# Attention stages: two PSUM banks for transposes in turn instead of three, two for slim scores instead of one

## The chip, the cores and the metric

One core of one Trainium2 chip. The metric is device time in microseconds (us) of one execution, as the median of several runs. The engines are TensorE (PE; its weight loads are listed apart as PEld), VectorE (DVE), ScalarE (ACT), GpSimd (POOL) and the DMA queue of SyncE (SP). Each runs its own instructions in program order, and they meet only in semaphores.

## What is computed

Two transformer layers over 1024 new frames and over 8 running streams of 16 frames, in float32, 16 heads of 64 channels. The first layer's attention ("fox") is causal with a forget bias, the second ("band") sees its own chunk and eight chunks of 64 frames before it. Each layer adds a SwiGLU. What matters here is the attention of one head; the rest of the network (projections, SwiGLU, norms) is left out:

```python
def fox_attention_prompt(q, k, v, logf):
    cum = jnp.transpose(jnp.cumsum(logf, axis=1), (0, 2, 1))
    def block(i):                                    # 128 queries
        s = jnp.einsum('bqhd,bkhd->bhqk', qb, k).astype(jnp.float32) * scale
        s = s + cq[..., :, None] - cum[..., None, :]
        s = jnp.where(key_pos[None, :] <= qpos[:, None], s, NEG_INF)
        p = jax.nn.softmax(s, axis=-1).astype(v.dtype)
        return jnp.einsum('bhqk,bkhd->bqhd', p, v)
    ...
def band_attention_prompt(q, k, v, rel_bias):
    ...
        s = jnp.einsum('bqhd,bkhd->bhqk', qs, ks).astype(jnp.float32) * scale + bias
        p = jax.nn.softmax(s, axis=-1).astype(vs.dtype)
        return jnp.einsum('bhqk,bkhd->bqhd', p, vs)
```

## The kernel before

Matmuls take float32 split in a high and a low part, to keep precision. The program runs stage after stage: projections, fox attention, output product, SwiGLU, projections, band attention, output product, SwiGLU. The change lies in `attention_block`, which runs twice, as "fox" and as "band".

A stage handles 8 pairs of heads, one after another; the middle pairs are iterations of one loop (`pairs_loop`). A pair is 18 units `n` (`order`): for each of two heads, nine query tiles of 128 rows, in the order 3, 7, 2, 6, 1, 5, 0, 4, S (`head_order`). S holds the rows of the 8 streams. The places of even number in a head (3, 2, 1, 0, S) are the slim tiles: at most 512 score columns, one PSUM bank. The others (7, 6, 5, 4) are wide and have two banks.

For each unit PE computes scores into PSUM (`score`, L1187), DVE takes the row maximum and moves biased scores to SBUF (`maximum`, L1120; its instruction is L1137), ACT makes the exponentials (L1084), DVE the inverse of the row sum (L1118), and POOL normalises (L987). Then PE transposes the probabilities 128 x 128 at a time into PSUM (`turn`, L1227; instruction L1238). A chunk `c` is up to four transposes that fill one PSUM bank. A fox head has 11 chunks and a band head 10. For each chunk ACT copies the bank out, rounded (the high part, L1091), DVE subtracts that from the bank (the low part, L1143), and PE multiplies both parts with the values (`values`, L1242; L1265). ACT and DVE add the halves of the result (L1097, L1160).

PSUM has 8 banks: one for slim scores, two for wide scores, three for transposes (`tp`, chunk `c` uses bank `c % TPS`), two for results. Two lines guard their reuse:

```python
    wait(pe, max_done, p * U + before + 1)              # score: bank free when an earlier unit's maximum is done
    wait(pe, tl_done, p * C + through_before(tp_of, c))  # turn: bank free when an earlier chunk's low part is done
```

The order of each engine's work is set by a table of ticks. Scores of unit `n` stand at tick 5n, a chunk's transposes at least 4 ticks after those of the chunk before, and the rest at fixed lags: maximum 1 tick after its score, high part 2 and low part 5 ticks after its transposes, values 13. Each engine writes its instructions in order of ticks. Ticks are not times: an engine runs on until a semaphore stops it.

In the band stage POOL also widens a bias (`band_bias`, L1021; L1025) per head, which waits for DMAs. SP loads the keys, queries and bias of the next pair's first head, then the next pair's values (`load_values`, L968; L971), which wait until POOL has split all values of this pair (L1008), and then the keys, queries and bias of the next pair's second head (`load_head`, L944; L948).

Of the kernel before, what the change touches and what calls it, by code (L numbers as in the profile page):

```python
# [20 lines left out]
P = 128  # L21
# [8 lines left out]
STREAMS = 8  # L30
# [8 lines left out]
WC = 512  # L39
# [10 lines left out]
def f32(ap):  # L50
    return ap.bitcast(F32)


def wait(eng, sem, count):


    if isinstance(count, int) and count <= 0:
        return
    eng.wait_ge(sem, count)
# [688 lines left out]
def attention_block(nc, name, ident, ks_d, qh_d, ql_d, v_parts, att, negcum=None, toep=None):  # L748
# [15 lines left out]
    fox = negcum is not None  # L764
    S = QT

    def width(i):
        return 2 if i == S else (i + 1 if fox else min(i, BAND_TILES) + 1)
# [7 lines left out]
    HU = len(head_order)  # L776
    U = len(order)
# [26 lines left out]
    C = len(chunks)  # L804
# [5 lines left out]
    last_of_head = [(hh + 1) * HU - 1 for hh in (0, 1)]  # L810
# [16 lines left out]
    def after(ticks, lag):  # L827
        return [t + lag for t in ticks]


    OPS, TPS, PARTS = 2, 3, 5 if fox else 6
    tp_of = [c % TPS for c in range(C)]
    if C % TPS == 1:
        tp_of[C - 1] = 1
    part_of, parts_used = [], 0
    for c, (g, _) in enumerate(chunks):
        if groups[g][1] == (S,):
# [20 lines left out]
    with Phase(nc, name) as ph:  # L858
        vraw = ph.sb("vraw", [P, KT, P])
        ks = [ph.sb(f"ks{i}", [P, KT * P], F32R) for i in range(2)]  # L860
# [13 lines left out]
        qs = [ph.sb(f"qs{i}", [P, STREAMS, 2, NEW], F32R) for i in range(2)]  # L874
# [12 lines left out]
            tnew = [ph.sb(f"tnew{i}", [P, NEW]) for i in range(2)]  # L887
            NB = 3

        sc = [ph.ps("sc_slim", [P, WC]), ph.ps("sc_wide", [P, 2 * WC])]  # L890
        tp = ph.ps("tp", [P, TPS, WC])
        op = ph.ps("op", [P, OPS, WC])

# [13 lines left out]
        def settle(eng, which="pool"):  # L907

            eng.sem_inc(waited[which], 1)

        def slot_of(n):
            return pr[order[n][1]]

        def bank_of(n):

            place = n % HU % 2
            before = n - 2 if n % HU > 1 else n - 1 if place == 0 else n - 3
            return sc[place], before

        def turned_view(c):  # L920
            src = tp[:, tp_of[c], 0:columns(c)]
            return src if part_of[c] != "own" else src.rearrange("p (b n) -> p b n", n=NEW)

        def part_view(part, c):
            return part[part_of[c]] if part_of[c] == "own" else part[part_of[c]][:, 0:columns(c)]

        def due(p, first, tick, ticks):

            for x, t in enumerate(ticks):
                if t == tick:  # L930
                    yield x, p
                elif t == tick + T and not first:
                    yield x, p - 1

        def pairs_loop(eng, steps):
            steps(0, range(T), True)
            with eng.Fori(1, PAIRS) as p:
                steps(p, range(T), False)
            steps(PAIRS - 1, range(T, out_at[-1] + 1), False)

        with nc.Block() as block:
# [172 lines left out]
            @block.vector  # L1114
            def _(dve):
                def inverse(p, n):
                    dve.wait_ge(exp_done, p * U + n + 1)
                    dve.reciprocal(inv[:, n:n + 1], rowsum[:, n:n + 1]).then_inc(inv_done, 1)  # L1118

                def maximum(p, n):  # L1120
                    hh, i = order[n]
                    w, s = width(i) * P, slot_of(n)
                    dve.wait_ge(qk_done, p * U + n + 1)
                    if fox:
                        if n in first_of_head:
                            dve.wait_ge(b_loaded[hh], (p + 1) * 16 * NB)
                        b = sbias[hh][:] if i == S else ncb[hh][:, 0:w]
                    else:
                        if n in first_of_head:
                            dve.wait_ge(bias_done, (2 * p + hh + 1) * 3)  # L1130
                        b = sbias[hh][:] if i == S else toe[hh][:, TOEP - P - w:TOEP - P]

                    turned = last_chunk[group_of[(hh, i)]] + 1 - CH
                    wait(dve, t_done, p * C + turned)
                    if not isinstance(p, int):
                        settle(dve, "dve")
                    dve.tensor_tensor_reduce(out=s[:, 0:w], in0=bank_of(n)[0][:, 0:w], in1=b,  # L1137
                                             scale=-1.0, scalar=BIG, op0=ALU.add, op1=ALU.min,
                                             accum_out=mneg[:, n:n + 1]).then_inc(max_done, 1)

                def split(p, c):
                    dve.wait_ge(th_done, p * C + c + 1)
                    dve.tensor_tensor(part_view(low, c), turned_view(c), f32(part_view(high, c)),  # L1143
                                      ALU.subtract).then_inc(tl_done, 1)

                def whole(p, g):
                    hh, ts = groups[g]
                    dve.wait_ge(half_done, p * G + g + 1)
                    to = att[hh * HD:(hh + 1) * HD, bass.ds(p, 1), ts[0] * P:(ts[-1] + 1) * P]
                    to = to.rearrange("r o n -> r (o n)")  # L1150
                    if ts == (S,):

                        dve.tensor_tensor(whole_out[:], op[0:HD, g % OPS, 0:2 * P], half_out[g % OPS][:],
                                          ALU.add).then_inc(sum_done, 1)
                        dve.wait_ge(sum_done, p * 2 + hh + 1)
                        cols = whole_out[:].rearrange("r (b y q) -> r b y q", b=STREAMS, y=2)
                        dve.tensor_tensor(to.rearrange("r (b q) -> r b q", b=STREAMS), cols[:, :, 0, :],
                                          cols[:, :, 1, :], ALU.add).then_inc(o_done, 1)
                        return
                    dve.tensor_tensor(to, op[0:HD, g % OPS, 0:2 * P], half_out[g % OPS][:], ALU.add).then_inc(o_done, 1)  # L1160

                def cached_sum(p, hh):
                    dve.wait_ge(cs_done, p * 2 + hh + 1)

                    wait(dve, qk_done, p * U + first_of_head[hh])
                    dve.tensor_reduce(cs[:].rearrange("k (b q) -> k b q", b=STREAMS),
                                      sc[0][:, 2 * P:].rearrange("k (b y q) -> k b q y", b=STREAMS, y=2),
                                      axis=mybir.AxisListType.X, op=ALU.add).then_inc(csum_done, 1)

                def steps(p, ticks, first):  # L1170
                    for tick in ticks:
                        for c, pp in due(p, first, tick, after(turn_at, LOW)):
                            split(pp, c)
                        for n, pp in due(p, first, tick, after(score_at, NORM)):
                            inverse(pp, n)
                        for n, pp in due(p, first, tick, after(score_at, MAX)):
                            maximum(pp, n)
                        for hh, pp in due(p, first, tick, after(streams_at, SUM)):
                            cached_sum(pp, hh)
                        for g, pp in due(p, first, tick, out_at):  # L1180
                            whole(pp, g)

                pairs_loop(dve, steps)

            @block.tensor
            def _(pe):
# [28 lines left out]
                def cached_scores(p, hh):  # L1215

                    n = last_of_head[hh]
                    pe.wait_ge(qs_done, (2 * p + hh + 1) * 2)
                    wait(pe, max_done, p * U + bank_of(n)[1] + 1)
                    for b in range(STREAMS):  # L1220
                        keys = slice((QT + b) * P, (QT + b + 1) * P)
                        cols = slice(2 * P + b * 2 * NEW, 2 * P + (b + 1) * 2 * NEW)
                        last = pe.matmul(sc[0][:, cols], ks[hh][:, keys], qs[hh][:, b, :, :].rearrange("r y q -> r (y q)"),
                                         start=b == 0, stop=b == STREAMS - 1)
                    last.then_inc(cs_done, 1)

# [418 lines left out]
def build(nc, a, o):  # L1645
# [84 lines left out]
    with Phase(nc, "all") as al:  # L1730
# [38 lines left out]
        with Phase(nc, "att0") as at, Phase(nc, "dist") as dist:  # L1769
            att = at.sb("turned", [P, PAIRS, TOK])  # L1770
            attention_block(nc, "fox", ident, ks_d, qh_d, ql_d, parts(avp, cav, avs), att, negcum=negcum)
            dense_block(nc, "aout", h, ident, half, weights(a["w_a_out"][0]), ("add", "add"), turned_src=att,
                        aside=Distances(dist, a["rel_bias"][0], line, toep))
# [43 lines left out]
```

## Time and profile before

| | |
|---|---|
| median of 3 runs | 3244.25 us (3237.11 to 3246.1) |
| profiled execution: time, span | 3239.74 us, 3238.0 us |
| PE, DVE, ACT, POOL busy, share of the span | 96%, 41%, 33%, 12% |
| fox stage, PE's first to last instruction | about 407 to 689 us |
| band stage, PE's first to last instruction | about 2007 to 2264 us |

The span runs from the first to the last instruction of the profiled execution; its own time has 1.74 us around that. The two attention stages are the only ones in which DVE, ACT and POOL are busy at once: they are a sixth of the span. Inside them one pair of heads repeats almost to the nanosecond, so a single pair can be read for all.

### The profile page before, as it was taken

How to read it: one execution, taken by the hardware profiler on the slowest of the kernel's cores; microseconds unless marked ns; L12 is line 12 of the kernel's file. 1: busy time of each engine (PE TensorE's matmuls, PEld its weight loads, DVE VectorE, ACT ScalarE, POOL GpSimd, SP SyncE). 2: the span in 40 equal slices, each digit the busy share in tenths (PEclk: the TensorE clock that was granted, in tenths of full speed). 3: DMA queues.
4: the chain of work that ended last, by engine and by line, in shares of the span. 5: the costliest groups of instructions: out<-in, count | busy, mean ns of one | idle time of the engine just before them, and what ended most of it. 6: DMA issues, size and time to landing. Idle time of an engine off the chain costs nothing. (4 is left out here: it accounts for less than half of the span.)

```text
span 3238.0 us, 46523 instructions
## 1 busy us (share of the span) xinstructions
PE 3095.1 (96%) x15703; PEld 2599.1 (80%) x15703; DVE 1327.5 (41%) x2706; ACT 1052.7 (33%) x2269; POOL 390.3 (12%) x702
## 2 busy tenths in 40 slices
PE   8999699989999999999989998999999999999998
PEld 6877489977888888888878886888778888888887
DVE  3122179962533333333333221888333333333333
ACT  4233178851411211111133222787232111122112
POOL 0000056620000000000000001666000000000000
PEclk9999899999999999999999998999999999999999
DMA  4788165523311111111016875563121111111101
GB/s 147 203 227 239 50 230 211 182 101 107 142 55 50 40 50 39 39 39 39 0 66 185 251 206 171 190 236 128 52 85 40 39 39 39 39 39 39 54 24 59
DMA packets 317136, 337.58 MB, mean 104 GB/s; under 512 B 29008, under 2 KB 260448, under 8 KB 312816
## 3 DMA queue, kind: packets, MB, share of 16 engines
q1 hardware_dynamic: 317040, 336.31, 32.4%
q8 instruction: 59, 0.97, 0.1%
q14 instruction: 37, 0.30, 0.0%
HBM read 238.46 MB, written 111.54 MB: 108 GB/s over the span
## 5 line engine op out<-in xcount | busy, mean ns | idle before, releaser
L230 PE MATMUL ffn_gu<-ffn_gh,ffn_xh 128*128 128x512 f32 x1584 | 638.2, 403 | 0.0
L232 PE MATMUL ffn_gu<-ffn_gh,ffn_xl 128*128 128x512 f32 x1584 | 620.2, 392 | 0.0
L231 PE MATMUL ffn_gu<-ffn_gl,ffn_xh 128*128 128x512 f32 x1584 | 618.2, 390 | 0.0
L1512 DVE TENSOR_TENSOR all_h<-ffn_dn,all_h 128x1024 f32<-128x1024 f32 x198 | 242.5, 1225 | 354.0 <-PE ffn_dn L232 354.0
L1496 DVE TENSOR_TENSOR ffn_hid<-ffn_gu,ffn_gate 128x256 f32<-128x256 f32 x198 | 83.8, 423 | 723.3 <-ACT ffn_gate L1489 723.3
L232 PEld LDWEIGHTS ffn_gu<-ffn_gh,ffn_xl 128*128 128x128 f32 x1584 | 297.8, 188 | 66.4
L1489 ACT ACTIVATE ffn_gate<-ffn_gu 128x256 f32<-128x256 f32 x198 | 75.7, 382 | 834.5 <-PE ffn_gu L232 834.5
L231 PEld LDWEIGHTS ffn_gu<-ffn_gl,ffn_xh 128*128 128x128 f32 x1584 | 298.9, 189 | 57.5
L230 PEld LDWEIGHTS ffn_gu<-ffn_gh,ffn_xh 128*128 128x128 f32 x1584 | 298.2, 188 | 56.0
L230 PE MATMUL ffn_dn<-ffn_dh,ffn_hidh 128*128 128x512 f32 x792 | 308.3, 389 | 2.9 <-DVE ffn_hidl L1507 2.9
L232 PE MATMUL ffn_dn<-ffn_dh,ffn_hidl 128*128 128x512 f32 x792 | 308.7, 390 | 0.0
L231 PE MATMUL ffn_dn<-ffn_dl,ffn_hidh 128*128 128x512 f32 x792 | 308.1, 389 | 0.0
L1503 ACT ACTIVATE ffn_hidh<-ffn_tps 128x256 fp32r<-128x256 f32 x198 | 75.5, 381 | 437.8 <-PE ffn_tps L1467 437.8
L230 PEld LDWEIGHTS ffn_dn<-ffn_dh,ffn_hidh 128*128 128x128 f32 x792 | 148.7, 188 | 34.1 <-DVE ffn_hidl L1507 3.3
L230 PE MATMUL qkvw_acc<-qkvw_h,qkv_xh 128*128 128x512 f32 x432 | 174.5, 404 | 0.0
L232 PEld LDWEIGHTS ffn_dn<-ffn_dh,ffn_hidl 128*128 128x128 f32 x792 | 148.7, 188 | 30.9
L231 PEld LDWEIGHTS ffn_dn<-ffn_dl,ffn_hidh 128*128 128x128 f32 x792 | 148.7, 188 | 30.8
L230 PE MATMUL band_inw_acc<-band_inw_h,band_in_xh 128*128 128x512 f32 x432 | 172.9, 400 | 0.0
L232 PE MATMUL qkvw_acc<-qkvw_h,qkv_xl 128*128 128x512 f32 x432 | 170.5, 395 | 0.0
L231 PE MATMUL qkvw_acc<-qkvw_l,qkv_xh 128*128 128x512 f32 x432 | 170.2, 394 | 0.0
L232 PE MATMUL band_inw_acc<-band_inw_h,band_in_xl 128*128 128x512 f32 x432 | 169.4, 392 | 0.0
L231 PE MATMUL band_inw_acc<-band_inw_l,band_in_xh 128*128 128x512 f32 x432 | 168.8, 391 | 0.0
(257 smaller groups left out, 5417.1 us busy)
## 6 DMA issues: line engine op xcount, KB each, us to landing
ffn_graw<-in_w_gate_up SPq DMA_DIRECT2D x40, 1024.0 KB, 7.5
ffn_draw<-in_w_down SPq DMA_DIRECT2D x22, 1024.0 KB, 4.9
fox_ks<-k_split SPq DMA_DIRECT2D x16, 1088.0 KB, 5.6
band_ks<-k_split SPq DMA_DIRECT2D x16, 1088.0 KB, 5.7
qkvw_raw<-in_w_a_in SPq DMA_DIRECT2D x5, 2048.0 KB, 9.7
out<-qkvw_stage SPq DMA_DIRECT2D x36, 256.0 KB, 3.3
q_high<-qkvw_th SPq DMA_DIRECT2D x72, 128.0 KB, 2.4
q_low<-qkvw_tl SPq DMA_DIRECT2D x72, 128.0 KB, 2.4
```

Source lines behind the costliest of these rows:

```text
L230: pe.matmul(out, xh, wh, start=first, stop=False)
L231: pe.matmul(out, xh, wl, start=False, stop=False)
L232: return pe.matmul(out, xl, wh, start=False, stop=last)
L1489: act.activation(gate[:], gu[:, t % 2, 0:GW], ACT.Silu).then_inc(gate_ready, 1)
L1496: dve.tensor_tensor(hid[:], gu[:, t % 2, GW:2 * GW], gate[:], ALU.mult).then_inc(hid_ready, 1)
L1503: act.activation(hidh[:].rearrange("p c n -> p (c n)"), tps[:, 0:GW], ACT.Copy).then_inc(hidh_ready, 1)
L1512: dve.tensor_tensor(h[:, t, :], dn[:].rearrange("p a n -> p (a n)"), h[:, t, :], ALU.add).then_inc(dn_used, 1)
```

## The change

Of the three banks for transposes one is given to slim scores. `TPS` falls from 3 to 2, so that chunk `c` now waits for the low part of chunk `c - 2` and no longer of `c - 3`. Slim units take two banks in turn, so that a slim unit's score waits for the maximum of the slim unit two before it and no longer for the last one. The scores of the streams' cached keys, which lie in the bank of unit S, follow that bank. Wide units are as they were. Each engine issues the same instructions in the same order as before.

```diff
-    OPS, TPS, PARTS = 2, 3, 5 if fox else 6
+    OPS, TPS, PARTS = 2, 2, 5 if fox else 6
     tp_of = [c % TPS for c in range(C)]
-    if C % TPS == 1:
-        tp_of[C - 1] = 1
+    assert C % TPS == 0
...
-        sc = [ph.ps("sc_slim", [P, WC]), ph.ps("sc_wide", [P, 2 * WC])]
+        sc = [ph.ps("sc_slim0", [P, WC]), ph.ps("sc_slim1", [P, WC]), ph.ps("sc_wide", [P, 2 * WC])]
+        slims = [n for n in range(U) if n % HU % 2 == 0]
         tp = ph.ps("tp", [P, TPS, WC])
...
         def bank_of(n):
-            place = n % HU % 2
-            before = n - 2 if n % HU > 1 else n - 1 if place == 0 else n - 3
-            return sc[place], before
+            if n % HU % 2:
+                return sc[2], n - 2 if n % HU > 1 else n - 3
+            k = slims.index(n)
+            return sc[k % 2], slims[k - 2] - (U if k < 2 else 0)
...
-                                      sc[0][:, 2 * P:].rearrange("k (b y q) -> k b q y", b=STREAMS, y=2),
+                                      bank_of(last_of_head[hh])[0][:, 2 * P:].rearrange("k (b y q) -> k b q y", b=STREAMS, y=2),
...
-                        last = pe.matmul(sc[0][:, cols], ks[hh][:, keys], qs[hh][:, b, :, :].rearrange("r y q -> r (y q)"),
+                        last = pe.matmul(bank_of(n)[0][:, cols], ks[hh][:, keys], qs[hh][:, b, :, :].rearrange("r y q -> r (y q)"),
```

## Rows read from the trace of the kernel before

**Rows 1.** Busy time by stretch: start:end, length, then PE, PEld, DVE, ACT, POOL; last PEclk, DMA share, GB/s.

```profile
452.30:588.71 136.41, 133.96 (x1050) 126.20 (x1049) 123.65 (x361) 112.99 (x273) 87.70 (x137) 1.00 0.58 206
2109.44:2232.70 123.26, 117.73 (x905) 108.99 (x905) 110.07 (x354) 100.18 (x265) 87.40 (x160) 1.00 0.59 211
```

**Rows 2.** Waits, fox stage, 455 to 650 us: total us, times, longest.

```profile
PEld fox_tp L1238 <- DVE fox_low L1143: 3.2, 10, 0.3
PEld fox_op L1265 <- DVE att_turned L1160: 2.9, 6, 0.5
PE fox_op L1265 <- DVE att_turned L1160: 1.5, 6, 0.2
```

**Rows 3.** Idle time ahead of instructions on the fox slim bank, whole stage: releaser, us, times.

```profile
  PE fox_sc_slim L1201: 5.6, 16
  DVE fox_mneg L1137: 2.0, 2
```

**Rows 4.** The same for the band slim bank, whole stage.

```profile
  PE band_sc_slim L1210: 6.4, 7
  DVE band_mneg L1137: 1.4, 2
```

**Rows 5.** Timeline of PE, one fox pair, transposes: start us, us, instruction.

```profile
526.69 0.60 PE L1238 MATMUL fox_tp<-all_ident,fox_pr 128*128 128x128 f32 x4
528.58 0.49 PE L1238 MATMUL fox_tp<-all_ident,fox_pr 128*128 128x128 f32 x3
529.79 0.49 PE L1238 MATMUL fox_tp<-all_ident,fox_pr 128*128 128x128 f32 x3
...
533.74 0.51 PE L1238 MATMUL fox_tp<-all_ident,fox_pr 128*128 128x128 f32 x3
...
543.53 0.60 PE L1238 MATMUL fox_tp<-all_ident,fox_pr 128*128 128x128 f32 x4
...
546.63 0.49 PE L1238 MATMUL fox_tp<-all_ident,fox_pr 128*128 128x128 f32 x3
```

**Rows 6.** Timeline of DVE, the same fox pair, low parts and one maximum.

```profile
526.89 0.69 DVE L1143 TENSOR_TENSOR fox_low<-fox_tp,fox_high 128x512 fp32r<-128x512 f32 x1
...
529.27 1.23 DVE L1137 CUSTOM_DVE_ANT_0 fox_pr<-fox_sc_wide,fox_ncb 128x1024 f32<-128x1024 f32 x1 [0.35 <-PE fox_tp L1238]
...
530.42 0.69 DVE L1143 TENSOR_TENSOR fox_low<-fox_tp,fox_high 128x512 fp32r<-128x512 f32 x1
...
533.88 0.68 DVE L1143 TENSOR_TENSOR fox_low<-fox_tp,fox_high 128x512 fp32r<-128x512 f32 x1
...
543.50 0.69 DVE L1143 TENSOR_TENSOR fox_low<-fox_tp,fox_high 128x512 fp32r<-128x512 f32 x1
...
547.24 0.69 DVE L1143 TENSOR_TENSOR fox_low<-fox_tp,fox_high 128x512 fp32r<-128x512 f32 x1
```

**Rows 7.** Timeline of PE, one band pair, transposes.

```profile
2146.56 0.38 PE L1238 MATMUL band_tp<-all_ident,band_pr 128*128 128x128 f32 x2
...
2149.05 0.54 PE L1238 MATMUL band_tp<-all_ident,band_pr 128*128 128x128 f32 x3 [1.01 <-POOL band_pr L987]
...
2153.43 0.70 PE L1238 MATMUL band_tp<-all_ident,band_pr 128*128 128x128 f32 x4
```

**Rows 8.** Timeline of DVE, the same band pair, low parts.

```profile
2146.36 0.69 DVE L1143 TENSOR_TENSOR band_low<-band_tp,band_high 128x512 fp32r<-128x512 f32 x1
...
2153.88 0.67 DVE L1143 TENSOR_TENSOR band_low<-band_tp,band_high 128x512 fp32r<-128x512 f32 x1
```

**Rows 9.** Timeline of the SP queue, band stage: first load of a pair's values, twice.

```profile
2132.82 0.38 SPq L971 DMA_DIRECT2D band_vraw<-band_v  x1
...
2163.54 0.38 SPq L971 DMA_DIRECT2D band_vraw<-band_v  x1
```

**Rows 10.** Timeline of POOL, band stage: the bias of a pair's second head.

```profile
2145.69 0.29 POOL L1025 COPY band_sbias<-band_tnew 128x128 f32<-128x128 f32 x1 [2.02 <-DVE band_mneg L1137]
```

**Rows 11.** Waits, band stage, 2040 to 2260 us.

```profile
PE band_tp L1238 <- POOL band_pr L987: 9.7, 7, 2.5
```

## The prediction

> **What bounds the kernel now.** I read the busy time by stretch first, to see which engine has no room in the attention stages. Four fox pairs take 136.41 us, 34.10 a pair, and PE is busy for 133.96 of them, 98%; DVE is busy for 123.65, 91% [rows 1]. Four band pairs take 123.26 us, 30.8 a pair, with PE at 117.73, 96% [rows 1]. So PE sets the pace of fox, with DVE close behind, and any time for which PE is made to wait there is added to the stage unless another wait of PE goes for it. Outside these stages nothing is touched.
>
> Then the waits: what stops PE today? In 195 us of fox (5.72 pairs) the waits of PE and its weight loads come to 3.2 us for the low part of an earlier chunk, which is the guard of the transposes' banks, and to 2.9 and 1.5 us for a result bank [rows 2]: 7.6 us, or 1.33 a pair. No score waits for a maximum in that list. Over the whole fox stage, instructions on the slim bank waited for a maximum 2 times, 2.0 us in all [rows 3], and in band 2 times, 1.4 us [rows 4]. So of the two kinds of bank that the change trades, the one that is given up is waited for already, and the one that is gained is not.
>
> **The change part by part.** Instructions, their order and their sizes stay. Only two waits move.
>
> *The second slim bank.* A slim score may now start before the last slim maximum is done. The most it can save is the waits for such a maximum: 2.0 + 1.4 = 3.4 us [rows 3, 4], each with two occurrences for sixteen heads, so at starts and not in the steady pairs. PE reaches a slim score only after the wide score and the chunks between, and by then the maximum is long done. I take nothing, with bounds of 0 and a gain of 3.4 us.
>
> *Two transpose banks, fox.* Chunk c + 2 may start only after the low part of chunk c. Numbering the first head's chunks 0 to 10, I set the end of each low part against the start of the transposes two chunks later, in one pair. Chunk 4 starts at 526.69 and the low part of chunk 2 ends at 526.89 + 0.69 = 527.58: PE would have to wait 0.89 [rows 5, 6]. Chunk 6 starts at 529.79 and the low part of chunk 4 ends at 530.42 + 0.69 = 531.11: 1.32 [rows 5, 6]. Chunk 5 comes only 0.26 too early by the same comparison with chunk 3, which the 0.89 before it covers.
>
> Do these two waits add? Only if the low part of chunk 4 moves with PE. It does: on DVE it stands behind the maximum of 1024 columns, and that one waited 0.35 us for PE's transposes [rows 6], those of chunk 5 at 528.58 [rows 5], since it overwrites the probabilities which chunk 5 reads. Chunk 5 is behind chunk 4 on PE. So a wait of 0.89 at chunk 4 pushes chunk 5, the maximum and the low part of chunk 4 alike, and chunk 6 waits 1.32 more: 2.21 for this head.
>
> After that PE is 2.21 us later than before. Chunk 9 at 533.74 would be too early for the low part of chunk 7 (533.88 + 0.68 = 534.56) by 0.82 [rows 5, 6]. This is paid only in so far as that low part, too, moves by more than 1.39. DVE isn't held by PE there (its row has no wait before it), so it makes up time out of the 9% that it is idle. I take nothing for it, and 0.82 as the bound above.
>
> The second head reads the same: 543.50 + 0.69 = 544.19 against 543.53 is 0.66, and 547.24 + 0.69 = 547.93 against 546.63 is 1.30 [rows 5, 6], together 1.96. A pair pays 2.21 + 1.96 = 4.17 us.
>
> What goes in exchange is the wait of today: PE comes later, so the low parts and result banks it waits for now are ready. That is at most 1.33 a pair [rows 2]. Some of it stands ahead of chunk 4 and stays. So a pair gains between 2.84 and 4.17 us; I take the middle, 3.5, as both kinds of wait are spread over the head. Eight pairs: 28 us. The wide bounds: if the low parts did not move at all, each head would pay its largest wait only, 1.32 + 1.30 - 1.33 = 1.29 a pair, 10 us. If all moved fully and nothing went in exchange, 4.17 + 2 x 0.82 = 5.81 a pair, 46 us.
>
> *Two transpose banks, band.* The same comparison: chunk 4 at 2146.56 against 2146.36 + 0.69 = 2147.05 is 0.49. The row at 2153.43 is chunks 8 and 9, two transposes each; chunk 9 starts about 0.26 into it, and the low part of chunk 7 ends at 2153.88 + 0.67 = 2154.55: 0.86 [rows 7, 8]. That is 1.35 a head, 2.7 a pair if the second head pays as much. But this stage has another clock. SP loads a pair's values at 2132.82 and the next pair's at 2163.54, 30.72 later [rows 9], which is the length of a pair. In between, POOL waits 2.02 us until 2145.69 for the second head's bias [rows 10], which is queued on SP behind those values; then it normalises late, and PE waits for it (1.01 us in this pair [rows 7], 9.7 us in 220 us or 7.1 pairs [rows 11], 1.36 a pair). The next values are loaded only after POOL has split this pair's. So 12.9 us of the 30.7 are DMA, which PE's lateness does not lengthen, and PE's wait for POOL is cover: the new 2.7 replaces up to 1.36 of it. A pair gains 0 to 1.34; what falls inside the 17.8 us behind the bias lengthens the circle, and both waits of the first head do (2146.56 and 2153.69). So I take 0.9, 7 us for eight pairs, with bounds of 0 and 2.7 x 8 = 22.
>
> *Sum.* 28 + 7 + 0 = 35 us. Against the profiled execution's own time of 3239.74 (span 3238.0) this gives 3275. That execution lies 4.5 us under the median of the runs shown; on the median it is 3279. I say 3278.
>
> **Rivals.**
>
> *DVE makes up the time.* If low parts keep their times, and today's waits vanish, fox costs 10 us and band nothing, 3250 to 3254; a little less, and it is inside 0.3%, about 10 us, which is what a measurement of this kernel can tell from no change. For it: DVE has 9% idle. Against it: the 0.35 us that ties the maximum, and with it the low part, to PE's own transposes.
>
> *Everything adds up.* Every low part moves with its chunk: 46 + 22 = 68 us, 3312. It decides if DVE turns out to have no slack, since its 9% includes hand-overs. Against it: most low parts start without a wait.
>
> *Slim scores were the brake, and the kernel gets faster.* DVE waited 5.6 us for the streams' slim scores in fox [rows 3] and 6.4 us for slim scores in band [rows 4]. If a free bank let PE write them earlier, and the low parts came earlier by as much, 5.6 + 6.4 + 3.4 = 15 us would go: 3229. The point from which it decides: PE must stand at a slim score waiting for the bank. Rows 3 and 4 show it doing so four times in all. The Trainium skill (Perfetto Trace Analysis, Optimization Strategy) says that a gap which repeats on the engine that should be saturated can mean too little PSUM for the next tile. By that rule the bank should go where the gaps are. Here the gaps on PE that repeat are those at the transposes, so the rule, too, speaks for the third transpose bank.
>
> *The clock falls.* PE would be idle for about 10% of fox and not 2%. If the granted clock fell from its full level (1.00 in both stretches [rows 1], so 2.4 GHz) for a fifth of a stage's time to half, a tenth of its work would be late: 3.4 us a fox pair and 3.1 us a band pair, 52 us in all, 3330. Against it: in band PE already pauses for 1.01 us [rows 7], and the clock there reads 1.00 [rows 1]. The Trainium skill (TensorE: Matmul & The Clock Gate, A second HAM failure mode: psum-queue depth-cycling) tells of a kernel in which short pauses between groups, from cycling through PSUM banks, made the clock go back and forth. The band rows do not bear that out.
>
> **How the numbers follow.** The forecast, slower by 23 to 44 us, has 0.82; DVE making up the time 0.05; all adding up 0.08; the clock 0.03; slim scores 0.02. The forecast's own span is 2.84 x 8 on the profiled time (3262) to (4.17 + 1.34) x 8 = 44 on the median (3288). The range takes in part of the neighbours on both sides, and is 3260 to 3298. Faster by over 0.3%: 0.02; within: 0.05; slower: 0.93.
>
> **What would show it.** Waits of the transposes (L1238) for the low part should rise from 3.2 us to some 20 to 25 us in the same length of fox, at chunks 4 and 6 of each head and hardly elsewhere. A fox pair should take 37.6 us and a band pair 31.7, with PE's share in fox down to about 89% and the clock still 1.00. POOL's wait for the bias in band should shrink. No wait of scores for maxima should be missed. It is wrong if a fox pair stays under 35.5 us, if waits appear at chunks 8 and 9 in fox, if the band pair stays at 30.8 or goes over 32.5, or if the slim scores start earlier relative to the chunks around them.

## The result

The changed kernel takes 3281.98 us in the median (3280.6 to 3282.46, 4 runs), the kernel before 3245.05 (3237.11 to 3246.1, 4 runs). The ratio is 1.0122 with a 95% interval of 1.011 to 1.0134: slower by 37 us. The forecast was 3278, in a range of 3260 to 3298.

Both attention stages got longer and nothing else did. From PE's first instruction to its last, fox went from 281.4 to 316.7 us, 35.3 more (28 forecast), and band from 256.5 to 264.5, 8.0 more (7 forecast). The span grew by 42.1 in the profiled executions. That is 5 us more than the difference of the medians, since the profiled execution of the kernel before is 5 us faster than its median; so the time came out 4 us from the forecast, while the two stages grew by 43.3 in the traces, 8 more than the 35 of the forecast.

Busy time by stretch after the change: start:end, length, then PE, PEld, DVE, ACT, POOL; last the granted clock, DMA share and GB/s. Each row is four whole pairs, as in [rows 1]:

```profile
453.11:607.82 154.71, 136.15 (x1049) 125.80 (x1049) 125.83 (x361) 113.87 (x273) 87.64 (x136) 1.00 0.51 182
2112.17:2240.93 128.76, 119.20 (x907) 107.92 (x906) 111.25 (x353) 102.35 (x264) 87.53 (x161) 1.00 0.57 202
```

A fox pair takes 154.71 / 4 = 38.68 us and not 34.10; a band pair 32.19 and not 30.82. PE's busy time in fox is nearly what it was, 136 us against 134 [rows 1], but its share fell from 98% to 88%. DVE's fell as well, from 91% to 81%. So neither engine has much more to do; they wait for each other. The clock reads 1.00 in both, as before.

The waits of the same 195 us of fox as in [rows 2] (lines after the change are one higher, L1239 is the transposes and L1144 the low part); behind them the row for DVE in the kernel before:

```profile
PEld fox_tp L1239 <- DVE fox_low L1144: 31.3, 40, 1.4
PE fox_tp L1239 <- DVE fox_low L1144: 23.2, 40, 1.2
DVE fox_pr L1138 <- PE fox_tp L1239: 18.1, 20, 1.4
```

```profile
DVE fox_pr L1137 <- PE fox_tp L1238: 5.2, 12, 0.5
```

PE's and the weight loads' rows tell of the same waits (40 in each; in the timelines they stand at the same instructions), so they are not to be added. In the weight loads' row the wait for a low part was 3.2 us before [rows 2] and is now 31.3; in PE's row it is 23.2. The waits for a result bank [rows 2] are gone from the list. DVE in turn waits 18.1 us for PE's transposes, and 5.2 before.

Where the waits stand in a pair, from PE's timeline (start us, us, instruction, idle time before it and what ended it). The pair begins at 607.82; the rows are chunks 4, 6, 8, 9, 11, then 15, 17, 19, 20 of the second head, and the next pair's first:

```profile
614.86 0.66 PE L1239 MATMUL fox_tp<-all_ident,fox_pr 128*128 128x128 f32 x4 [0.64 <-DVE fox_low L1144]
...
619.39 0.55 PE L1239 MATMUL fox_tp<-all_ident,fox_pr 128*128 128x128 f32 x3 [1.20 <-DVE fox_low L1144]
...
622.06 0.60 PE L1239 MATMUL fox_tp<-all_ident,fox_pr 128*128 128x128 f32 x4
623.66 0.55 PE L1239 MATMUL fox_tp<-all_ident,fox_pr 128*128 128x128 f32 x3 [0.24 <-DVE fox_low L1144]
...
627.19 0.66 PE L1239 MATMUL fox_tp<-all_ident,fox_pr 128*128 128x128 f32 x4 [0.24 <-DVE fox_low L1144]
...
634.14 0.66 PE L1239 MATMUL fox_tp<-all_ident,fox_pr 128*128 128x128 f32 x4 [0.55 <-DVE fox_low L1144]
...
638.66 0.55 PE L1239 MATMUL fox_tp<-all_ident,fox_pr 128*128 128x128 f32 x3 [1.20 <-DVE fox_low L1144]
...
641.30 0.60 PE L1239 MATMUL fox_tp<-all_ident,fox_pr 128*128 128x128 f32 x4
642.93 0.55 PE L1239 MATMUL fox_tp<-all_ident,fox_pr 128*128 128x128 f32 x3 [0.27 <-DVE fox_low L1144]
...
646.47 0.66 PE L1239 MATMUL fox_tp<-all_ident,fox_pr 128*128 128x128 f32 x4 [0.25 <-DVE fox_low L1144]
```

The idle time in brackets is less than what is lost, since modelled ends of matmuls overlap it. Starts tell more. Against the pair of [rows 5], which begins at 520.51:

| chunk | start in the pair, before | after | later by | new there |
|---|---|---|---|---|
| 4 | 6.18 | 7.04 | 0.86 | +0.86 |
| 6 | 9.28 | 11.57 | 2.29 | +1.43 |
| 8 | 11.98 | 14.24 | 2.26 | -0.03 |
| 9 | 13.23 | 15.84 | 2.61 | +0.35 |
| 11 | 16.82 | 19.37 | 2.55 | -0.06 |
| 15 | 23.02 | 26.32 | 3.30 | +0.75 |
| 17 | 26.12 | 30.84 | 4.72 | +1.42 |
| 19 | 29.05 | 33.48 | 4.43 | -0.29 |
| 20 | 30.31 | 35.11 | 4.80 | +0.37 |
| next pair | 34.10 | 38.65 | 4.55 | -0.25 |

On DVE, in the same pair, the maximum of 1024 columns and the low parts of chunks 4 and 7:

```profile
617.50 1.23 DVE L1138 CUSTOM_DVE_ANT_0 fox_pr<-fox_sc_wide,fox_ncb 128x1024 f32<-128x1024 f32 x1 [1.35 <-PE fox_tp L1239]
...
618.65 0.69 DVE L1144 TENSOR_TENSOR fox_low<-fox_tp,fox_high 128x512 fp32r<-128x512 f32 x1
...
622.92 0.69 DVE L1144 TENSOR_TENSOR fox_low<-fox_tp,fox_high 128x512 fp32r<-128x512 f32 x1
```

The low part of chunk 4 ends at 619.34, and PE's chunk 6 starts at 619.39. The maximum ahead of it waited 1.35 us for PE; before it was 0.35 [rows 6]. This is the circle in one view: PE waited 0.64 at chunk 4 for DVE, so DVE waited for PE, and so PE waits again at chunk 6.

The waits in band, 2072 to 2292 us, and then two rows of the kernel before in the 220 us of [rows 11]:

```profile
PEld band_tp L1239 <- DVE band_low L1144: 28.4, 42, 1.3
...
PE band_tp L1239 <- DVE band_low L1144: 15.2, 28, 0.9
...
POOL band_sbias L1026 <- DMA band_tnew<-stream_bias: 9.6, 7, 2.0
...
PE band_tp L1239 <- POOL band_pr L988: 0.2, 1, 0.2
```

```profile
PEld band_tp L1238 <- DVE band_low L1143: 10.9, 13, 1.7
...
PE band_tp L1238 <- DVE band_low L1143: 2.2, 8, 0.9
```

PE's wait for POOL, 9.7 us before [rows 11], is 0.2: waits for low parts, 15.2 us in PE's row and not 2.2, have taken its place.

### The profile page after: what moved, and what is told of

The parts are those of the page before. It is cut to its first block and busy times, and to the rows that moved or that the text cites. A ratio compares the mean times of both kernels' runs of the same rounds, so it can differ in the third digit from the quotient of the medians.

```text
span 3280.1 us, 46483 instructions
## 1 busy us (share of the span) xinstructions
PE 3100.9 (95%) x15703; PEld 2595.2 (79%) x15703; DVE 1334.1 (41%) x2706; ACT 1058.7 (32%) x2269; POOL 390.5 (12%) x702
```

## The experiments

Times are medians, each beside runs of the kernel before on the same chip. A pair's length is a quarter of a stretch of four pairs in the trace.

### One slim bank again

```diff
-            k = slims.index(n)
-            return sc[k % 2], slims[k - 2] - (U if k < 2 else 0)
+            k = slims.index(n)
+            return sc[0], slims[k - 1] - (U if k < 1 else 0)
```

> The changed kernel with one part undone: two transpose banks as changed, but all slim scores in one bank again (the second slim bank is left unused). Theory: the cost comes from the transpose banks alone and the second slim bank is worth nothing, so the time stays at that of the changed kernel, 3282 us within 3, and a fox pair at 38.7 us, a band pair at 32.2. Rival: the second slim bank gives back part of what the transposes lose, up to the 15 us of the forecast's rival on slim scores; then this kernel is slower than the changed one, up to 3297, and scores (L1210) wait for a maximum (L1138) in each pair.

It took 3285.49 us (3284.17 to 3286.11), ratio to before 1.0131 (1.0114 to 1.0148). The fox pair is 154.65 / 4 = 38.66, that of the changed kernel. Idle time ahead of instructions on the slim bank, fox and then band, as in [rows 3, 4]:

```profile
494.04:648.69 154.65, 136.13 (x1048) 125.81 (x1049) 125.83 (x361) 113.93 (x273) 87.69 (x136) 1.00 0.51 181
```

```profile
  DVE fox_mneg L1138: 2.0, 2
```

```profile
  DVE band_mneg L1138: 1.5, 2
```

The two occurrences in each stage are back, 2.0 and 1.5 us as before the change; no steady pair waits for the slim bank. Four band pairs of this trace take 128.4 us, 32.1 a pair. So the steady loss is the transposes' alone. The median is 3.5 us above the changed kernel's, half a microsecond more than was expected, but from another set of runs, and the traces put only 0.6 us of it into the attention stages (fox 315.8 against 316.7, band 266.0 against 264.5). What the second slim bank gives is somewhere between nothing and 3.5 us; this run doesn't settle it.

### The maximum later on DVE, fox

```diff
+    if fox:
+        MAX = 3
     T = U * TICK
```

> The changed kernel, with DVE's maximum two ticks later in the fox stage (lag 3 in place of 1), so that the low part of chunk 4 stands ahead of the maximum of 1024 columns on DVE and no longer behind it. Theory: PE's waits add up because that low part is tied, through the maximum, to PE's own later work; in the changed kernel it starts 2.4 us after its high part is done. Untied, PE's wait at chunk 6 of each head (1.20 us idle, 1.4 us in starts) goes: a fox pair falls from 38.7 to about 36 us and the kernel from 3282 to about 3261. Rival: DVE simply has too little time between transposes and the order on it is of no matter; the pair stays at 38.7 within 0.5, the kernel within 4 us of 3282, or gets slower as maxima come later.

It took 3258.37 us (3255.12 to 3261.75), ratio 1.005 (1.0033 to 1.0067). Stretch of four fox pairs, then PE's transposes of chunks 4 and 9 in one pair (the others have no idle time before them up to the second head), then DVE's low part of chunk 4 and the maximum of 1024 columns, now in this order:

```profile
486.60:628.59 141.99, 135.90 (x1051) 126.15 (x1050) 126.96 (x361) 113.26 (x272) 87.85 (x137) 1.00 0.55 198
```

```profile
529.42 0.66 PE L1241 MATMUL fox_tp<-all_ident,fox_pr 128*128 128x128 f32 x4 [0.71 <-DVE fox_low L1146]
...
536.80 0.55 PE L1241 MATMUL fox_tp<-all_ident,fox_pr 128*128 128x128 f32 x3 [0.22 <-DVE fox_low L1146]
```

```profile
530.82 0.69 DVE L1146 TENSOR_TENSOR fox_low<-fox_tp,fox_high 128x512 fp32r<-128x512 f32 x1
532.05 1.22 DVE L1140 CUSTOM_DVE_ANT_0 fox_pr<-fox_sc_wide,fox_ncb 128x1024 f32<-128x1024 f32 x1 [0.54 <-PE fox_tp L1241]
```

The pair is 35.50 and not 38.68 (about 36 was expected), and the wait at chunk 6 is gone. Nothing was added to PSUM and no work was taken from DVE. The rival, that DVE has too little time in any order, falls: with the same work in another order two thirds of the loss in fox are given back. The edit moves every maximum of the stage, and with it several places in DVE's order, so the run doesn't tell how much of the gain is the longest maximum's alone.

### The bias loads first, on the changed kernel and on the one before

```diff
                     load_head(p + 1, 0)
+                    if not fox:
+                        load_bias(p + 1, 1)
                     load_values(p + 1)
-                    load_head(p + 1, 1)
+                    load_keys(p + 1, 1)
+                    if fox:
+                        load_bias(p + 1, 1)
```

`load_keys` and `load_bias` are the two halves of `load_head`. The changed kernel with it:

> The changed kernel, with the band stage's bias loads of the second head issued ahead of the next pair's values on SP (the keys and queries stay behind them), so that POOL no longer waits for that bias. Theory: in the changed kernel PE's waits for low parts set the band pair, and the loads are nearly covered (POOL waits 1 to 1.8 us for the bias, PE hardly ever for POOL): the pair goes from 32.2 to 31.6 to 32.1 us, the kernel gains 0 to 5 us, 3277 to 3282. Rival: the circle of loads still sets the pair; it falls by 1.4 us or more, 11 us or more in all, under 3271.

The kernel before with it:

> The kernel before, with the same move of the band stage's bias loads. Theory: there the circle of loads (values, then the second head's bias, then POOL, then the next values) sets the band pair at 30.8 us; without it PE's 1.4 us a pair of waiting for POOL goes, the pair falls to 28.8 to 29.5, the kernel by 10 to 16 us to about 3232. Together with the same move on the changed kernel this says that the change costs a band pair 2.3 to 3 us where no loads cover it, and not 1.4. Rival: the circle is no bound and POOL's wait is hidden; the time stays at 3245 within 4, and the change costs band the same 1.4 us a pair with or without it.

They took 3281.34 us (3280.13 to 3283.35), ratio 1.0118 (1.0101 to 1.0135), and 3229.16 us (3228.39 to 3231.93), ratio 0.9958 (0.9944 to 0.9972). Stretches of four band pairs, of the changed kernel and of the one before, each with the move:

```profile
2112.26:2240.45 128.19, 119.43 (x906) 108.09 (x906) 110.67 (x353) 102.00 (x264) 87.37 (x161) 1.00 0.58 202
```

```profile
2074.56:2192.62 118.06, 116.94 (x906) 108.72 (x905) 110.00 (x354) 99.83 (x265) 87.40 (x160) 1.00 0.63 220
```

The changed kernel's pair hardly moves, 32.19 to 32.05 (both the pair and the time are where they were expected), and that of the kernel before falls from 30.82 to 29.51 (just above the 28.8 to 29.5 that was expected); PE's share there rises to 99%. So before the change the circle of loads set the band pair, 1.31 us over what it takes without, and after it the transposes' banks set it. Where no loads cover it the change costs 32.05 - 29.51 = 2.54 us a band pair; with the loads it showed as 1.37. The move alone makes the kernel before faster by 14 us. Of these, 13.0 are in the band stage of the traces (256.5 to 243.5 us): for the most part eight times 1.31, and besides one pair of the kernel before, the second, that took 34.02 us and now takes 29.51. The pairs of band are not all alike before the change; those of fox agree within 0.03 us from the second on.

### A buffer of its own for tile 7

```diff
+        pr7 = [pr[7], ph.sb("pr7b", [P, width(7) * P])]
...
-            return pr[order[n][1]]
+            hh, i = order[n]
+            return pr7[hh] if i == 7 else pr[i]
...
-                    turned = last_chunk[group_of[(hh, i)]] + 1 - CH
+                    turned = last_chunk[group_of[(hh, i)]] + 1 - (C if i == 7 else CH)
```

The transposes read `slot_of(...)` to match.

> The changed kernel, with a buffer of its own for the probabilities of query tile 7 in each of the two heads, so that the maximum of 1024 columns no longer overwrites what chunk 5 (and 16) still reads and need not wait for those transposes. Theory as the prediction put it: the tie of the low part of chunk 4 to PE runs through chunk 5's transposes; DVE waits 1.35 us for them in the changed kernel, and without that PE's wait at chunk 6 falls by as much, 2.4 us a pair, to about 36.3 us, the kernel to about 3263. Rival: the tie runs through the scores that this maximum reads, which PE also makes only after chunk 4 and right before chunk 5; then only the length of chunk 5's transposes is saved, some 0.5 us per head at most: a fox pair at 37.7 to 38.4, the kernel at 3274 to 3280.

It took 3280.42 us (3279.45 to 3282.95), ratio 1.0115 (1.0098 to 1.0132). Four fox pairs, then DVE's maximum of 1024 columns in the two heads:

```profile
493.11:645.84 152.73, 136.11 (x1049) 125.81 (x1049) 125.64 (x361) 114.24 (x273) 87.89 (x136) 1.00 0.51 184
```

```profile
502.50 1.23 DVE L1140 CUSTOM_DVE_ANT_0 fox_pr7b<-fox_sc_wide,fox_ncb 128x1024 f32<-128x1024 f32 x1 [1.05 <-PE fox_sc_wide L1215]
...
521.54 1.22 DVE L1140 CUSTOM_DVE_ANT_0 fox_pr<-fox_sc_wide,fox_ncb 128x1024 f32<-128x1024 f32 x1 [1.06 <-PE fox_sc_wide L1215]
```

The maximum no longer waits for transposes, but 1.05 us for its own scores. They, too, stand behind chunk 4 on PE. The pair is 38.18, 0.50 less, as the rival said. The time only just misses its 3280: the median falls by 1.6 us, the fox stage of the trace by 4.6. So the tie that the prediction named is there, but it runs through the scores; the transposes of chunk 5 that the row names came 0.3 us after them.

### Half of a low part

```diff
+                    if fox and c in (7, 18):
+                        some = slice(0, 2 * P)
+                        dve.tensor_tensor(part_view(low, c)[:, some], turned_view(c)[:, some],
+                                          f32(part_view(high, c)[:, some]), ALU.subtract).then_inc(tl_done, 1)
+                        return
```

> The changed kernel, where DVE makes the low part of chunks 7 and 18 of the fox stage for the first 256 of 512 columns only (this leaves part of the computation out): some 0.27 us of DVE's work less just ahead of the transposes of chunks 9 and 20, which wait for it. In the changed kernel PE comes to those 0.37 us later, relative to before, than to chunk 8. Theory: DVE doesn't catch up there, and that wait is as long as DVE is late; it shrinks by 0.27 a head, a fox pair from 38.66 to about 38.1, the kernel from 3282 to about 3278. Rival: the wait at chunk 9 is hidden in the wait at the next chunk or head, so the pair stays at 38.6 or above.

It took 3277.07 us (3272.77 to 3279.17), ratio 1.0099 (1.0082 to 1.0115). Four fox pairs, and PE's chunks 6, 8 and 9 in one pair:

```profile
488.62:641.13 152.51, 136.42 (x1048) 125.91 (x1049) 123.97 (x361) 113.23 (x273) 87.70 (x137) 1.00 0.51 184
```

```profile
576.46 0.55 PE L1244 MATMUL fox_tp<-all_ident,fox_pr 128*128 128x128 f32 x3 [1.20 <-DVE fox_low L1149]
...
579.10 0.60 PE L1244 MATMUL fox_tp<-all_ident,fox_pr 128*128 128x128 f32 x4
580.46 0.55 PE L1244 MATMUL fox_tp<-all_ident,fox_pr 128*128 128x128 f32 x3
```

The idle time before chunk 9 is gone while that before chunk 6 stays, and the pair is 38.13, shorter by 0.55, which is twice the 0.27 us taken from DVE. So the wait at chunk 9 is a term of its own: what is taken from DVE ahead of it, PE gets back in full.

### The loads' move and one more edit, on the kernel before

The kernel before with the bias loads first, and either the maximum later in fox or tile 7's own buffer:

> The kernel before (three transpose banks), with the band stage's bias loads moved and with the maximum two ticks later in the fox stage, the two edits that gave time back on their own. Theory: with three banks PE does not wait for the low part that the order on DVE delays, so the second edit gives little here: between nothing and the 0.3 us a pair by which PE waits for a low part today, 3226 to 3230 against 3229 with the bias move alone. Rival: the tie costs the kernel before as well, as much as a tenth of what it costs the changed one or more, and a fox pair falls from 34.10 to under 33.7, the kernel under 3226; or the later maximum makes exponentials and normalising late and the kernel slower than 3232.

> The kernel before, with the band stage's bias loads moved and a buffer of its own for tile 7's probabilities in each head, so that DVE's maximum of 1024 columns no longer waits 0.35 us for chunk 5's transposes. Theory: PE sets the pace with three banks, and DVE's 0.35 us are idle time off the path but for the low part behind it; 3226 to 3230, a fox pair at 33.7 to 34.1. Rival: no change at all, 3229 within 2 and 34.1.

They took 3229.52 us (3224.97 to 3231.09), ratio 0.9958 (0.9941 to 0.9975), and 3224.01 us (3221.68 to 3229.36), ratio 0.9943 (0.9927 to 0.996). Four fox pairs of each:

```profile
484.42:618.45 134.03, 133.26 (x1050) 126.19 (x1049) 125.30 (x361) 112.92 (x273) 87.98 (x137) 1.00 0.58 209
```

```profile
483.17:617.37 134.20, 132.90 (x1051) 125.72 (x1049) 124.40 (x361) 112.38 (x273) 87.89 (x137) 1.00 0.58 209
```

A fox pair is 33.51 and 33.55, and 34.10 with the move of the loads alone, so the tie cost the kernel before 0.55 to 0.6 us a pair as well, more than was expected of three banks. The expectation took 0.3 us a pair for what PE waits for low parts today; the weight loads' row gives 3.2 us in 5.72 pairs [rows 2], 0.56 a pair. For the second kernel the median agrees: 5 us under the move of the loads alone, for 8 x 0.55 = 4.4 in the trace. For the first it doesn't: the median is that of the move alone, with runs from 3225 to 3231. Its trace, with the shorter pairs, is that of the fastest of the four, 4.2 us under the traced run of the move alone. That is left open. The second kernel has the lowest median here, 20 us under the kernel before, but its interval overlaps that of the move alone, so the times don't show that its second edit makes the kernel faster; the traces show it for the fox pair.

The runs also make a table of fox pairs, two banks against three, with the old order on DVE and with the maximum later: 38.68 - 34.10 = 4.58 us for the missing bank with the old order, 35.50 - 33.51 = 1.99 with the maximum later.

## Why the prediction was right, and where a size was off

**What bounds the kernel** held. PE set the pace of fox, and its new waits lengthened the pair, less what the old ones gave back. The time lies nearer to the forecast than its parts do, and that is luck: in the traces fox grew by 7 us more than was forecast and band by 1 more, and 5 us of that vanish in the medians.

**The second slim bank** was taken as nothing, with at most 3.4 us. No steady pair shows it, and the 3.5 us between medians are at that bound; the traces put only 0.6 of them into the two stages.

**The waits in fox** were set at 0.89 and 1.32, then 0.66 and 1.30, from low parts against starts in one pair of the trace before; the starts after show 0.86, 1.43, 0.75 and 1.42. That they add up was the step on which the size hung, and it held: with the low part ahead of the maximum, the wait at chunk 6 was gone. Its reason was right only in part. The maximum is tied to PE by its scores, and the transposes that the profile named as what ended the wait were merely the later of the two by 0.3 us.

**The wait at chunk 9** is the term that was mis-sized. It was taken as nothing, with 0.82 as a bound, since DVE would make up time out of its idle 9%. The low part of chunk 7 would have had to move by no more than 1.39 us. It ended 534.56 - 520.51 = 14.05 us into the pair before and 623.61 - 607.82 = 15.79 after: 1.74 later, 0.35 too late. The step that failed is the one that read from the rows before that DVE isn't held by PE there. Of the 1.74 the low part of chunk 4, behind the maximum that waited for PE, brings 0.92. The other 0.82 comes after it, and for 0.50 of it DVE is held by PE through ACT. ACT copies chunk 6 out before it makes the exponentials of 1024 columns, and DVE's inverse of their row sum stands ahead of the next maximum and of the low part of chunk 7. First ACT, then DVE, each before the change and after:

```profile
530.32 0.49 ACT L1091 ACTIVATE fox_high<-fox_tp 128x384 fp32r<-128x384 f32 x1 [0.30 <-PE fox_tp L1238]
530.71 1.14 ACT L1084 ACTIVATE fox_pr<-fox_pr,fox_mneg 128x1024 f32<-128x1024 f32 x1
...
619.97 0.49 ACT L1092 ACTIVATE fox_high<-fox_tp 128x384 fp32r<-128x384 f32 x1 [2.11 <-PE fox_tp L1239]
620.36 1.14 ACT L1085 ACTIVATE fox_pr<-fox_pr,fox_mneg 128x1024 f32<-128x1024 f32 x1
```

```profile
532.82 0.14 DVE L1118 RECIPROCAL fox_inv<-fox_rowsum 128x1 f32<-128x1 f32 x1
...
621.62 0.16 DVE L1119 RECIPROCAL fox_inv<-fox_rowsum 128x1 f32<-128x1 f32 x1 [0.50 <-ACT fox_pr L1085]
```

ACT waits 2.11 us for PE's transposes of chunk 6, its exponentials come 2.34 later in the pair, and DVE stands idle for 0.50 that it did not lose before. This second tie is read from the trace; no run takes it away by itself. With the maxima later DVE has no such wait there, and chunk 9 still loses 0.3 us, so the tie isn't the whole reason. Two heads make 0.35 + 0.37 = 0.72 us a pair, 5.8 us in all, most of the 7 by which fox was forecast too short. The half low part above shows that PE pays this wait. The four other waits came out 4.46 and not 4.17, which is 2.3 us.

**What goes in exchange** was taken as 0.67 a pair, the middle of 0 to 1.33. The negative entries in the table are 0.63, with some new waits in them (0.24 and 0.25 of idle time at chunk 11 and at the next pair's first). The bound itself was too high: it adds 2.9 and 1.5 us for a result bank [rows 2], which are the same six waits in the weight loads' row and in PE's, as above. Without the 1.5 it is 6.1 us, 1.07 a pair, and the middle 0.53. That the middle came out so well is luck in part.

**Band** was taken as 0.9 of 0 to 1.34 a pair, and is 1.37. The stage as a whole grew by 8.0 for 7, but only as the stage before had its one pair of 34.02 us; eight times 1.37 would be 11. Both parts of the reasoning measured well with the loads moved: new waits 2.54 (2.7 by the rows), of which the circle of loads covered 1.31 (1.36). The difference of the forecast's two numbers, 1.34, was the upper end of its range, and that was the better choice: with PE's own waits longer than the circle, taking the circle away gives only 0.14 a pair (32.19 to 32.05). The row that the forecast took for POOL's wait for the bias [rows 10] names a maximum of DVE as what ended it, and not a DMA; that the loads were behind it was shown only when they were moved and POOL's wait in the steady pairs went.

**The rivals.** DVE making up the time, and all adding up, were the two sides of the same question. The loss of 4.58 a pair lies between their 1.29 and 5.81, nearer the second; of the 0.82 at chunk 9 some 0.36 was paid. Slim scores were no brake. The clock stayed at 1.00 in fox with PE busy for 88% and with pauses of up to 1.20 us in each head. The Trainium skill (TensorE: Matmul & The Clock Gate, A second HAM failure mode: psum-queue depth-cycling) tells of a kernel in which short pauses, from cycling through PSUM banks, made the clock go back and forth. That did not appear here. The Trainium skill (Perfetto Trace Analysis, Optimization Strategy) also says that a repeating gap on the engine that should be saturated can mean too little PSUM. The trace agrees: the weight loads waited 3.2 us at the transposes before [rows 2], and 31.3 when a bank was taken from there.

**The signs.** The clock at 1.00 and PE's share (88% for about 89%) came as forecast, and the two pairs came out longer, 38.68 for 37.6 and 32.19 for 31.7. The waits for low parts are 31.3 us in the row that was 3.2, over the 20 to 25 that were forecast. One of the named signs of being wrong did come: waits at chunk 9 of both heads (0.35 and 0.37), though none at chunk 8.

## What to carry to other kernels

Before moving a buffer from one use to another, set the end of each release against the start of the use that would then need it, instruction by instruction over one period: here that gave four of the six losses in a fox pair to about a tenth of a microsecond, and the place of the other two, at chunk 9 of each head, but not their size. Then ask for each whether the releasing instruction moves along with the waiting engine, through whatever stands ahead of it in its own queue, also by way of a third engine; if so the waits add, and idle time of the releasing engine is no credit. Such a tie can be cheaper to cut than a buffer is to find: here moving the maxima two ticks later, the longest of them behind one subtraction, gave back 3.2 of 4.6 us a pair.

## What the runs showed beyond that

A row's releaser names the last of several that an instruction waits for: the maximum's 1.35 us were put down to transposes, and without them 1.05 us remained for its scores. And a wait that seemed to belong to POOL, 1.36 us a band pair, was the end of a circle through a DMA queue; issuing three loads of the bias ahead of three loads of the values was worth 14 us.
